# A two-block denoising layer on eight cores: tokens dealt out anew, as half a sample and a prompt, or three prompts, per core

### Which function is being tuned?

```python
D_MODEL, D_FF, DN_HEADS, DN_HEAD_DIM, CHUNK = 1024, 2816, 8, 128, 64

def _swiglu(x, wg, wu, wd):
    return (silu(x @ wg) * (x @ wu)) @ wd

def _mixer(u, s0_f, s0_b, n_rows, p):
    proj = u @ p['w_in']                      # bg, cg, xa, qkv, z, ga, gb, b_raw, a_raw
    y_a = (bg * _conv_rows(cg * xa, p['conv_w'], n_rows)) @ p['conv_out_w']
    qkv = silu(_conv_rows(qkv, p['dn_conv_w'], n_rows))
    q, k, v = l2norm(q) * 128 ** -0.5, l2norm(k), v
    o_f, s_f = _gated_delta_chunked(q, k, v, g[0], beta[0], s0_f)
    o_b, s_b = _gated_delta_chunked(flip(q), flip(k), flip(v), flip(g[1]), flip(beta[1]), s0_b)
    o = rmsnorm(o_f + flip(o_b)) * p['dn_norm_w'] * silu(z)
    y_b = o @ p['dn_out_w']
    return (sigmoid(ga) * y_a + sigmoid(gb) * y_b) @ p['w_o'], s_f, s_b

def _layer(x, cond, s0_f, s0_b, n_rows, p):
    sh1, sc1, g1, sh2, sc2, g2, sh3, sc3, g3 = silu(cond) @ p['ada_w'] + p['ada_b']
    x = x + 0.5 * g1 * _swiglu(_modulate(_rmsnorm(x), sh1, sc1), ffn1...)
    mix, s_f, s_b = _mixer(_modulate(_rmsnorm(x), sh2, sc2), s0_f, s0_b, n_rows, p)
    x = x + g2 * mix
    return x + 0.5 * g3 * _swiglu(_modulate(_rmsnorm(x), sh3, sc3), ffn2...), s_f, s_b
```

### Which lines change?

The tokens are dealt out anew, and every core runs the same program. The columns of a core are three segments: "p" (256 columns), "s" (512) and "o" (512), T = 1,280 in all. Cores 0 to 3 have a prompt in "p", the half of a sample that they answer for in "s", and the other half of that sample in "o". Cores 4 to 7 have three prompts in "p" and "s", and zeros in "o". Cores 1 and 3 hold their tokens in reverse order with the two directions exchanged, so that "o" always lies behind "s". The segment "o" goes through the first block and k and v only, and through the backward direction of the delta rule, which then reaches "s"; q, the other products of the mixer and the second block are made for TF = 768 columns. Sixteen lanes of 128 tokens go through the merges as before, now six forward and ten backward, where a group of eight that holds both directions is evicted in two instructions. The scan has eight steps as before, and steps whose output isn't needed make none.

In the first block the first six feature tiles of gate and up are made for "s", then for "p", then for "o", and the others for the three segments tile by tile; in the second block it is three tiles and the segments "s" and "p". The norms of "p" and "o" stand between those groups. The conditioning is made for two vectors, one for "p" and one for "s" and "o". Three of the eight down chunks of the first block come through the ring, and the down weights of the second block are loaded once `mi_a` of head 7 is there. The input comes segment by segment. The core of the diff:

```diff
-T = 1024
+T = 1280
+TF = 768
+TO = 512
...
+ALONE = 6
+SPAN = {"p": slice(0, 256), "s": slice(256, 768), "o": slice(768, 1280)}
+WIDE = {"p": 256, "s": 512, "o": 512}
+SEGS = ("spo", "sp")
+UNITS = [[(seg, ft) for seg in SEGS[l] for ft in range(n)] + [(seg, ft) for ft in range(n, NFT) for seg in SEGS[l]] for l, n in ((0, ALONE), (1, 3))]
...
+        FWD = [0, 1, 7, 6, 2, 3, 4, 5]
+        BWD = [15, 14, 13, 12, 11, 10, 9, 8]
+        PARTS = ((0, 6, 0), (6, 8, 1), (8, 16, 1))
+
+        def lane_parts(d):
+            return PARTS[0:2] if d == 0 else PARTS[2:3]
...
-        add_gu(0, 0, 6)
-        add_ada(4, 5)
-        add_gu(0, 6, 9)
-        add_ada(5, 6)
-        add_gu(0, 9, 11)
-        add_ada(6, 10)
+        add_gu(0, 0, 4)
         for n in range(6):
-            add_chunk(("qkv", n), w_qkv[n], 4096, (pa_mm, 4 * n + 3))
+            add_gu(0, 4 + n, 5 + n)
+            add_ada(4 + n, 5 + n)
+        add_gu(0, 10, 11)
+        for j in range(5, 8):
+            add_chunk(("dn", j), w_down[0][j], 2816, (dn_mm, (0, j, "o")))
+        for n in range(6):
+            add_chunk(("qkv", n), w_qkv[n], 4096, (pa_mm, (4 * n + 3, "o" if n > 1 else "f")))
             if n == 0:
                 add_chunk("rows", w_rows, 256, (row_mm, "rp"))
...
+            def norm_sum(k, seg, j):
+                q.wait_ge(*nsq.at((k, j, seg)))
+                if j == 0 and seg == "o":
+                    q.wait_ge(*rln.at((k, "s")))
+                if j == 0 and k == 1 and seg == "p":
+                    q.wait_ge(*mod_done.at(9))
+                c = SPAN[seg]
+                e.matmul(sum_bank(k, seg)[:, 0:WIDE[seg]], lhsT=onesb, rhs=scrb[j % 2][:, c], start=(j == 0), stop=(j == 7)).then_inc(*nmm.up((k, j, seg)))
...
+            def gu_unit(l, n):
+                seg, ft = UNITS[l][n]
                 q.wait_ge(*loaded(("gu", l, ft // 2)))
+                if n >= 3:
+                    before = UNITS[l][n - 3]
+                    q.wait_ge(*hm.at((l, before[1], before[0])))
+                elif l:
+                    q.wait_ge(*xup.at((1, 3 + 2 * n, "p")))
                 r = slot(("gu", l, ft // 2))
-                for c in range(8):
...
+                for m in range(2):
+                    for c in range(8):
+                        if ft == 0 and m == 0:
+                            q.wait_ge(*(u_odd if l == 0 and seg == "s" and c % 2 else u_done).at((2 * l, c, seg)))
+                        o = (m * 8 + c) * 256 + (ft % 2) * 128
+                        i = e.matmul(ps[:, m * 512:m * 512 + WIDE[seg]], lhsT=r[:, o:o + 128], rhs=u_of(c, seg), start=(c == 0), stop=(c == 7))
+                    i.then_inc(*(u_mm if m else g_mm).up((l, ft, seg)))
+
...
+                if n == ALONE - 2:
+                    for j in range(NT):
+                        norm_sum(0, "p", j)
+                elif n == 2 * ALONE - 2:
+                    for j in range(NT):
+                        norm_sum(0, "o", j)
...
+            def qkv_unit(i, part):
                 r, o = slot(("qkv", i // 4)), (i % 4) * 1024
-                for c in range(8):
-                    q.wait_ge(*u_done.at((1, c, half)))
-                    m_ = e.matmul(pst[(i + 2) % 3][:, half * 512:(half + 1) * 512], lhsT=r[:, o + c * 128:o + (c + 1) * 128], rhs=uT[:, c, half * 512:(half + 1) * 512],
-                                  start=(c == 0), stop=(c == 7))
-                return m_
+                ps = qkv_psum(i, part)
+                if part == "o":
+                    q.wait_ge(*pa_dve.at((i - 2, "o", "r") if i >= 10 else (5, "f", "r")))
+                    for c in range(8):
+                        q.wait_ge(*u_done.at((1, c, "o")))
+                        m_ = e.matmul(ps, lhsT=r[:, o + c * 128:o + (c + 1) * 128], rhs=uO[:, c, :], start=(c == 0), stop=(c == 7))
+                else:
+                    if i < 3:
+                        q.wait_ge(*xup.at((0, 3 + 2 * i, "o")))
+                    else:
...
-                        m_ = e.matmul(b, lhsT=r[:, part * 1024 + c * 128:part * 1024 + (c + 1) * 128], rhs=uT[:, c, cols], start=(c == 0), stop=(c == 7))
+                        m_ = e.matmul(b[:, 0:384], lhsT=r[:, part * 1024 + c * 128:part * 1024 + (c + 1) * 128], rhs=uF[:, c, cols], start=(c == 0), stop=(c == 7))
...
+                def out(dst, ps, d, turned):
+                    for s0, s1, k in lane_parts(d):
+                        n = s1 - s0
+                        o = (s0 % 8) * 64
+                        i = e.activation(out=blocks(dst[:, s0:s1, :], b, 1 - k if turned else k), in_=ps[:, o:o + n * 64].rearrange("p (t n b) -> p t n b", t=n, b=b), func=AF.Identity)
+                    return i
+
...
+                if n == ALONE - 3:
+                    for j in range(NT):
+                        square(0, "p", j)
+                    rstd_of(0, "p")
+                elif n == ALONE - 1:
+                    for j in range(NT):
+                        apply(0, "p", j)
+                elif n == 2 * ALONE - 3:
+                    for j in range(NT):
+                        square(0, "o", j)
+                    rstd_of(0, "o")
+                elif n == 2 * ALONE - 1:
+                    for j in range(NT):
+                        apply(0, "o", j)
...
-                    e.tensor_tensor(out=blocks(Mh[d], b, d), in0=bank(2 * d + lv % 2).rearrange("p (t n b) -> p t n b", t=8, b=b),
-                                    in1=blocks(over(merge[d][lv], 8), b, d), op=ALU.mult).then_inc(*m_dve.up((h, d, lv)))
+                    for s0, s1, k in lane_parts(d):
+                        n = s1 - s0
+                        o = (s0 % 8) * 64
+                        i = e.tensor_tensor(out=blocks(Mh[:, s0:s1, :], b, k), in0=bank(2 * d + lv % 2)[:, o:o + n * 64].rearrange("p (t n b) -> p t n b", t=n, b=b),
+                                            in1=blocks(over(merge[k][lv], n), b, k), op=ALU.mult)
+                    i.then_inc(*m_dve.up((h, d, lv)))
 
...
+                    for d, to in (((0, 0),), ((0, 1),), ((0, 2), (1, 5)), ((0, 3), (1, 4)))[n4]:
                         q.wait_ge(*s_out.at((d, k)))
-                        seg = n4 if d == 0 else 3 - n4
-                        e.dma_start(out=(sf_out, sb_out)[d][seg, h], in_=So32[k % 2][:, d, :]).then_inc(*st_state[d][k % 2].up(k, 16))
...
+            x_part("s")
+            q.wait_ge(*w_in_slot[3].at(3))
+            x_part("p")
+            q.wait_ge(*loaded(("gu", 0, 0)))
+            x_part("o")
...
+    turned = [False, True, False, True, False, False, False, False]
...
-        is_sample = core < 2
+        is_sample, flip = core < 4, turned[core]
+        s = slice(None, None, -1) if flip else slice(None)
+        xc = np.zeros((T, D), f32)
+        s0f = np.zeros((H, 128, 128), f32)
+        s0b = s0f
+        cond = np.stack([A(c_ctx), A(c_ctx)], axis=-1)
         if is_sample:
```

More of the change, by code:

```diff
@@ L155, in build_nc @@
[L155 to L166, removed]
@@ L176, in build_nc @@
[L176 to L183, removed]
@@ L195, in colv, with tiles @@
[L195 to L199, removed]
+        def tiles(a):
+            return a.rearrange("p (t n) -> p t n", n=128)
+        kq = [carve(2048) for _ in range(H)]
+        vtok = [carve(1280) for _ in range(H)]
+        zc = carve(8 * TF).rearrange("p (j t) -> p j t", j=8)
+        Dx = [carve(1024, F32) for _ in range(2)]
@@ L376, in norm_sum @@
[L376 to L385, removed]
@@ L387, in dense, with ada @@
-            def dense(ps, lhs, rhs, n):
-                for half in range(2):
+            def ada(g):
+                q.wait_ge(*loaded(("ada", g)))
+                r = slot(("ada", g))
+                for t4 in range(4):
+                    col = g * 4 + t4
+                    for c in range(8):
+                        i = e.matmul(bank(7)[:, 2 * col:2 * col + 2], lhsT=r[:, c * 512 + t4 * 128:c * 512 + (t4 + 1) * 128], rhs=scb[:, c, :],
+                                     start=(c == 0), stop=(c == 7))
+                i.then_inc(*ada_mm.up(g))
@@ L441, in down @@
+            def down(l, k):
+                segs = SEGS[l]
+                last = len(UNITS[l])
+                for m in range(8 * len(segs)):
+                    seg, j = segs[m // 8], m % 8
+                    if l == 0 and j >= 5:
+                        q.wait_ge(*loaded(("dn", j)))
+                        w = slot(("dn", j))
+                    else:
+                        q.wait_ge(*ld_dn[j].at(l))
+                        w = wdn[l][j]
                     if m < 6:
-                        q.wait_ge(*(hm.at((l, 20)), sg.at((l, 21)), hm.at((l, 21)))[m // 2])
+                        by, ft = UNITS[l][last - 3 + m // 2]
+                        q.wait_ge(*hm.at((l, ft, by)))
@@ new lines, in _ @@
+            for g in range(4):
+                ada(g)
+            q.wait_ge(*mod_done.at(0))
+            for n in range(len(UNITS[0])):
+                gu_unit(0, n)
+                if n == ALONE - 2:
```

(82 more changed lines are left out.)

1240 lines of the change are left out of this document (634 added, 606 removed).

### What did one profiled run look like?

How to read it: one execution, slowest core, us unless ns; L and a number is a source line. 1 busy time by engine, 2 the same in 40 slices (tenths; PEclk the granted TensorE clock), 3 DMA queues, 4 the chain that set the end, 5 groups by cost and what they waited for, 6 DMA issues and landing times.

```text
span 1192.6 us, 22016 instructions; the slowest of 8 cores (1183.6 to 1192.6 us)
## 1 busy us (share of the span) xinstructions
PE 1051.2 (88%) x8134; PEld 542.5 (45%) x8134; DVE 602.8 (51%) x1055; ACT 509.7 (43%) x727; POOL 101.0 (8%) x210
## 2 busy tenths in 40 slices
PE   1399999999989678979898888889899999999996
PEld 0144444444444354636464555546444444444442
DVE  5511112113778586768687878787547522111123
ACT  3411111123798775657575665666410631111121
POOL 2010000000000111112020201111000000000000
PEclk9999999999989889899898989898999999999999
DMA  8998796442340135050514325140857367730002
GB/s 193 161 167 143 131 166 117 74 88 108 70 73 17 16 65 93 13 102 16 98 38 78 58 57 94 23 81 14 144 128 174 54 120 134 136 71 1 1 36 106
DMA packets 31879, 103.06 MB, mean 86 GB/s; under 512 B 5984, under 2 KB 15712, under 8 KB 24224
## 3 DMA queue, kind: packets, MB, share of 16 engines
q0 software_dynamic: 15840, 79.90, 39.0%
q1 hardware_dynamic: 15936, 21.76, 5.5%
HBM read 168.57 MB, written 12.58 MB: 152 GB/s over the span
## 4 chain that ended last, share of the span: by engine, by line
PE 69%; DVE 10%; ACT 8%; issue 7%; DMA 4%; SPq 1%; DVEq 0%; ACTq 0%; POOL 0%; POOLq 0%
PE ps L405 25%; PE ps L447 13%; PE ps L581 11%; PE ps L390 3%; PE ps L761 2%; PE ps L807 2%; DMA t_ring<-w_ada 2%; DMA t_xT<-xT 2%; PE ps L640 2%; PE ps L630 1%; PE ps L648 1%; PE ps L481 1%; ACT t_arena L1007 1%; DVE t_scr L1256 1%; DVE t_arena L1320 1%
## 5 line engine op out<-in xcount | busy, mean ns | idle before, releaser
L405 PE MATMUL ps<-t_uT,t_ring 128*128 128x512 bf16 x1408 | 307.6, 382 | 5.3 <-ACT t_uT L865 4.8
L405 PEld LDWEIGHTS ps<-t_uT,t_ring 128*128 128x128 bf16 x1408 | 138.3, 98 | 173.1 <-issue 9.8
L581 PE MATMUL ps<-t_uT,t_ring 128*128 128x512 bf16 x736 | 189.1, 403 | 22.0 <-ACT t_xT L977 12.4
L1177 DVE TENSOR_TENSOR t_arena<-t_scrb,ps 128x1024 bf16<-128x1024 bf16 x38 | 46.4, 1221 | 218.4 <-PE ps L405 218.4
L447 PE MATMUL ps<-t_arena 128*128 128x512 bf16 x704 | 156.3, 379 | 0.0
L878 ACT ACTIVATE t_scrb<-ps 128x1024 bf16<-128x1024 f32 x38 | 38.9, 1024 | 222.5 <-PE ps L405 222.5
L581 PEld LDWEIGHTS ps<-t_uT,t_ring 128*128 128x128 bf16 x736 | 69.9, 102 | 103.6 <-issue 44.6
L825 ACT ACTIVATE t_scrb<-t_xT 128x512 bf16<-128x512 f32 x64 | 39.4, 628 | 180.9 <-DVE t_xT L1131 156.8
L447 PEld LDWEIGHTS ps<-t_arena 128*128 128x128 bf16 x704 | 68.8, 98 | 82.5
L1131 DVE SCALAR_TENSOR_TENSOR t_xT<-ps,t_modx,t_xT 128x512 f32<-128x512 f32 x48 | 36.0, 750 | 137.9 <-PE ps L447 124.7
L481 PE MATMUL ps<-t_uT,t_ring 128*128 128x512 bf16 x384 | 89.7, 387 | 1.2 <-ACT t_uT L838 0.9
(11 more groups left out here) (220 smaller groups left out, 1413.8 us busy)
## 6 DMA issues: line engine op xcount, KB each, us to landing
t_ring<-w_gu POOLq DMA_DIRECT2D x22, 1024.0 KB, 10.0
t_ring<-w_ada POOLq DMA_DIRECT2D x17, 1024.0 KB, 12.4
t_arena<-w_down POOLq DMA_DIRECT2D x16, 704.0 KB, 13.2
t_ring<-w_cxab POOLq DMA_DIRECT2D x8, 1024.0 KB, 16.8
t_ring<-w_qkv POOLq DMA_DIRECT2D x6, 1024.0 KB, 8.3
t_xT<-xT SPq DMA_DIRECT2D x8, 512.0 KB, 17.6
x_s<-t_xT SPq DMA_DIRECT2D x8, 512.0 KB, 2.7
t_ring<-w_zg POOLq DMA_DIRECT2D x8, 512.0 KB, 6.7
```

The source lines that it names most:

```text
L405: i = e.matmul(ps, lhsT=r[:, o:o + 128], rhs=uT[:, c, half * 512:(half + 1) * 512], start=(c == 0), stop=(c == 7))
L581: m_ = e.matmul(b, lhsT=r[:, part * 1024 + c * 128:part * 1024 + (c + 1) * 128], rhs=uT[:, c, cols], start=(c == 0), stop=(c == 7))
L1177: e.tensor_tensor(out=hT[:, ft, :], in0=scrb[ft % 2][:], in1=gu_pair(2 * ft + 1)[:], op=ALU.mult).then_inc(*hm.up((l, ft)))
```

### How long did it take before?

| what | before |
|---|---|
| median time of 3 runs | 1193.36 us (1193.02 to 1193.56) |
| profiled execution, span of the slowest core | 1192.6 us (cores 1183.6 to 1192.6) |
| TensorE busy | 1051.2 us, 88% |
| VectorE busy | 602.8 us, 51% |
| ScalarE busy | 509.7 us, 43% |
| GpSimd busy | 101.0 us, 8% |
| DMA packets, bytes | 31,879, 103.06 MB |
| HBM read, written | 168.57 MB, 12.58 MB |
| mean granted TensorE clock of the eight cores | 0.960 to 0.970 |

### What happened to the run time?

New time over old: 1.0059, so slower.

| what | before | after |
|---|---|---|
| median time | 1193.19 us (4 runs) | 1200.97 us (4 runs) |
| ratio of the times, 95% interval | | 1.0059 (1.0042 to 1.0076) |
| profiled execution, slowest core | 1192.6 us | 1199.9 us |
| mean granted clock of the eight cores | 0.960 to 0.970 | 0.943 to 0.950 |

The change made the kernel 0.6% slower, where 3.3% less had been forecast.

What follows compares the result with a forecast made beforehand. TensorE was taken to bound the kernel nearly everywhere, busy 1,051 of 1,193 us. The terms -30 - 23 - 7 - 3 + 10 + 10 + 4 = -39 turned 1193.4 into 1154 us, range 1130 to 1180.

Steps and rivals of the forecast that it cites:

- The two feed-forward blocks are a wash.: Gate, up and down: grow by a quarter in the first block (about +58 us), shrink by a quarter in the second (-58 us).
- Norm sums inside gate and up and late x cost 10 us.: First block: x arrives beside the first gate chunks, and TensorE waits for ScalarE's squares at two norm sums, +10 us.
- A quarter less in the fills (the dense products of the mixer inside the heads) gives back 30 of 47 us.: Heads: dense products of 189.1 us shrink by a quarter, 47 us of TensorE time; 30 taken since they cover waits.
- q, k and v +10 us.: q, k, v products: 24,576 to 26,624 columns, 8% of 89.7 us, with more pieces for ScalarE and VectorE, +10 us.
- The tail -23: Behind the last head: 93.9 us of dense products give back a quarter, -23 us.
- the norm before the second block +4: Ahead of the second block: the norm has only 256 columns of the output product to hide behind, +4 us.
- the front -7: Kernel start: the first 512 columns arrive sooner, while weights still pace the first matmul at 57.7 us, -7 us.
- The strongest way to the other side: Heads and first block: doubled pieces make heads +16 not -30, late weights and x add 25: 1225 us; slower overall 0.05.

### Why was the prediction wrong?

The change was forecast at 1154 us, 39 us faster, and measured at 1200.97 us against 1193.19, ratio 1.0059 (1.0042 to 1.0076). The direction was wrong and the time lies outside the range of 1130 to 1180.

The main cause is two losses that the new cut of the tokens brings: one more small product in every head, behind which TensorE waits (28 us, with no term in the forecast), and two norms inside gate and up of the first block (21 us, with 10 forecast). The cut itself does save time. With the transposes of k put back into one fill per head (two of ten tiles left out), and the norm sums of two segments left out of the first block, the changed kernel took 1152.8 us, ratio 0.9650 (0.9630 to 0.9671) to the kernel before. Alone, the first made the changed kernel 28 us faster (1175.5 us, ratio 0.9824) and the second 21 us (1179.05 us, ratio 0.9881), both by the ratios; together it was 49 us. That 1152.8 lies so near the forecast of 1154 is in part chance: 10 us of the norms had been in the forecast, and the misses that were left nearly cancel, as by that run's trace q, k and v stood 7 us over their forecast and the heads 11 us under.

Step by step:

- "The two feed-forward blocks are a wash." Right for the columns, and for the second block: it got 58.6 us shorter, with -61 forecast. The first block got 88.7 us longer, with 68 forecast, 10 of them for the norms.
- "Norm sums inside gate and up and late x cost 10 us." The mechanism was right, and the term was less than half of the price: 21 us went away with the sums, squares, Ln and Exp of the two segments. Before, the sums of all norms of the first block were done by 33.8 us, and TensorE then waited 12.0 us for conditioning weights, so they held up nothing. Now two of three stand between matmuls. TensorE idles before the sums and before the scaled inputs, and the work behind each idle stretch runs at a lower clock: over the 16.5 us around the norm of the third segment the granted clock was 0.73, and 16 matmuls of 256 columns took 3.35 us, 0.209 each, against 0.124 on average in this kernel. That step counted waits only. Some of the price is the late arrival of x: with four feature tiles per segment in place of six the kernel took 1206.4 us, 5.4 more. Without the sums the first block was still some 3 us over its forecast; 8.3 us of waits for the scaled inputs remained in it.
- "A quarter less in the fills (the dense products of the mixer inside the heads) gives back 30 of 47 us." It was too high for what it named. The kernel before with only these fills cut to 384 columns took 1179.07 us, ratio 0.9846 (0.9803 to 0.9888), 18 us less, while their busy time fell by 36. The fills cover waits of the merges and the scan, and when they shrink TensorE idles (67.9 us in place of 59.9) at a lower clock (0.89 in place of 0.93). Other savings of the change in the heads, which I had not priced, more than made up for it: with the transposes in one fill the heads took 388.8 us against 431.8, 43 us less. No run takes these savings apart. The rows show three of them: VectorE's busy time in the heads of the changed kernel went from 322.5 to 293.2 us, ScalarE's from 274.3 to 261.6, and a wait of 12.4 us of the kernel before, for ScalarE to evict the fills of the exponents (L977), is gone.
- What the sum had left out is the main miss in the heads. It has no term for this: ten tiles of transposed k take two fills, where eight took one. Fills alternate between two banks of PSUM, TensorE's output memory, and the one added makes a dense fill wait until ScalarE, at the norm of the outputs of the head before, gets to copy the transposes out. That wait was 25.9 us over eight heads, up to 3.8 us each, and the fill after it ran in 2.65 us, against 1.46 at full speed. The heads came out at 417.0 us, 14.8 less than before, where 30 had been forecast. Moving the second transpose fill one place later kept a wait of 26.4 us before the next dense fill, and the kernel took 1207.55 us; leaving it out brought the 28 us back.
- "q, k and v +10 us." It was +19.7. The columns account for 7.5. The rest was argued from the trace and not shown by a run: the transposes that turn the gates' rows, three groups in place of two, wait 11.3 us for ScalarE where they waited 3.2, and products wait 7.0 us for VectorE's part of the convolution where they waited 0.2. The granted clock went from 0.96 to 0.93.
- "The tail -23, the norm before the second block +4, the front -7." Together -26 forecast, -27.7 measured.
- The strongest way to the other side had been slower heads, by doubled evictions, together with late weights, 1225 us. Neither came: the heads got shorter, and gate and up waited for weights once, 5.1 us, before the first matmul. The kernel got slower by another way.

The sum closes. Of the 46 us between the forecast's -39 and the 7.3 us of the profiled executions, 21 lie in the first block, 15 in the heads (28 for the added fill, less 13 by which the rest of the heads beat its forecast) and 10 in q, k and v.

### What carries over to other kernels?

Count the places in a rotation of PSUM banks, not only the columns: a small product that takes one more place shifts those behind it to a bank that another engine may free later, and here an added fill of five transposes, 0.4 us, cost 3.5 us per head (28 us over eight). A norm, or any step in which TensorE and ScalarE answer each other, stayed free here only where TensorE had to wait for something else anyway (12.0 us for the conditioning weights, before the change); when the tokens are cut into more segments, look at where each segment's norm will stand. Work that fills waits gave back about half of its busy time when it shrank (18 of 36 us), as the waits stayed and the clock fell.

### What did the hardware show that I had not expected?

- The granted clock took part in each loss. It was 0.73 and 0.74 around the two norms, 0.90 in the heads of the changed kernel, and 0.93 there once the 3.8 us waits were gone. A down product of 22 matmuls of 512 columns took 4.75 us at a granted clock of 1.00 (0.216 each); of the 16 of 256 columns behind the norm of the third segment, which took 3.35 us, the first thirteen started 0.213 us apart, the lower of the two clock levels (1.2 GHz), and the last ones 0.110 apart, the higher (2.4 GHz). The Trainium skill, TensorE: Matmul & The Clock Gate, section "Wait — 56ns, not 53.3ns?", gives the columns divided by 1.2 GHz as the start-to-start time at the lower clock, and by 2.4 GHz plus about 2.5 ns at the higher. Estimated by that rule it is 0.213 us for 256 columns at the lower and 0.216 us for 512 at the higher, and the trace agrees with both.
- A norm inside running work brings two ACT_TABLE_LOAD on ScalarE, one ahead of Ln and one ahead of the next Silu, 1.28 us each in the trace. Behind the second come the Silu, VectorE's product, the scaled input and only then TensorE's next unit, which had waited 3.55 us. The Trainium skill, ScalarE: Activation LUTs, section "What ACT_TABLE_LOAD costs", has about 1283 ns for the load itself; the trace agrees. The drain of about 1380 ns that the section adds for each switch does not show here as a gap around the load: the next activation starts 1.29 us after the load does.

```profile
101.80 1.28 ACT L897 ACT_TABLE_LOAD   x1 [0.81 <-PE ps L404]
103.09 0.69 ACT L897 ACTIVATE t_rstd<-ps,t_mx 128x512 f32<-128x512 f32 x1
...
104.52 1.28 ACT L935 ACT_TABLE_LOAD   x1
```

- A down product of 22 matmuls of 256 columns started at 1170.76 us, and the next matmul at 1173.16, so 0.109 us each, half of the 0.218 us of a matmul of 512. Where TensorE kept running, a matmul of half the columns took half the time.
